# GLA and three RWKV pairs in one stage of a two-layer hybrid diffusion step, instead of two stages

## What was changed

The two mixer stages of a layer become one, without the barrier between them. Pair 1 takes GLA's working memory and banks 3 to 5, and each engine starts it once GLA's last output is written; pair 2 takes pair 0's memory and banks 0 to 2, once pair 0's output is written. Buffers are placed at chosen addresses (`Place`), the plain projections `P` stay allocated to the stage's end, and pair 1's buffers lie over them. The ada sets run in two groups: the first with two raw buffers, the second with three. The order of the calls on every engine is rewritten; what each call does is unchanged.

```diff
@@ a new class in build() @@
+        class Place:
+            def __init__(self, at):
+                self.at = at
+            def __call__(self, name, shape, dt=F32):
+                names[0] += 1
+                put = nc.alloc_sbuf_tensor_at(f"{name}_{names[0]}", shape, dt, offset=self.at)
+                self.at += (4 * math.prod(shape[1:]) + 31) // 32 * 32
...
@@ Pair.__init__, and Gla.__init__ in the same way @@
-            def __init__(self, scope, sems, lay, pr, banks, shared, PR, TG, AL, MO, shared_free=None):
+            def __init__(self, place, sems, lay, pr, banks, shared, PR, TG, AL, MO, shared_free=None):
-                self.XQ = sb(scope, "power_and_q", [128, 2, NCH, 2, C])
+                self.XQ = place("power_and_q", [128, 2, NCH, 2, C])
...
@@ the two stages become one @@
-        def gla_and_pair_stage(lay, P, PR, TG, AL, MO, sets, ada_first, ada_to, following):
-        def two_pairs_stage(lay, PR, TG, AL, MO, sets, ada_first, ada_to, following):
+        def mixers_stage(lay, bounds, P, PR, TG, AL, MO, sets, ada_first, ada_to, following):
+            floor, above, ceiling = bounds
+            with nc.Block() as block:
+                G_AT, B_AT = Place(above), Place(floor)
+                G = Gla(G_AT, SEMS[5:10], lay, (3, 4, 5), P, MO)
+                mod_row = G_AT("mod_row", [128, 1, 2, ADA_W // 2])
+                B = Pair(B_AT, SEMS[15:20], lay, 1, (3, 4, 5), 6, PR, TG, AL, MO)
+                size = B_AT.at - floor
+                assert B_AT.at <= G_AT.at - 2048 and G_AT.at + size <= ceiling
+                A_AT, C_AT = Place(ceiling - size), Place(ceiling - size)
+                A = Pair(A_AT, SEMS[0:5], lay, 0, (0, 1, 2), 6, PR, TG, AL, MO)
+                C = Pair(C_AT, SEMS[20:25], lay, 2, (0, 1, 2), 6, PR, TG, AL, MO)
+                B.shared_free, C.shared_free = (A.act_done, A.AC["s6_1"]), (B.act_done, B.AC["s6_1"])
+                half = sets // 2
+                C_RAW = Place(B_AT.at)
+                ADAS = (Ada(None, SEMS[10:15], 2, [7] * half, 1, None, mod_row),
+                        Ada(C_RAW, SEMS[26:32], 3, [7] * half, 1, None, PR[:, 0:2 * NP - 2:NP, 0:ADA_W // 2].unsqueeze(1)))
+                assert C_RAW.at <= A_AT.at - size
+                second = ada_first + half * ADA_J
+                bias_done = SEMS[25]
+                def ada(pe, s, kt):
+                    if s % 2 < half:
+                        before = s // 2 * half + s % 2
+                        if before and kt == 0:
+                            pe.wait_ge(bias_done, before)
+                        ADAS[s // 2].products(pe, 1)
...
+                def after_gla(eng):
+                    eng.wait_ge(G.dve_done, G.DV["out2"])
+                def after_first_pair(eng):
+                    eng.wait_ge(A.dve_done, A.DV["out"])
+                def ada_load(sp, g, a, b):
+                    ADAS[g].load(sp, (ada_first, second)[g], range(min(a, KT * half), min(b, KT * half)))
                 @block.sync
                 def _(sp):
                     G.sp_state_in(sp)
                     A.sp_state_in(sp)
-                    ADA.load(sp, ada_first)
-                    ADA.load_next(sp, following)
+                    ada_load(sp, 0, 2, 8)
                     G.sp_state_out(sp)
+                    ada_load(sp, 0, 8, 16)
+                    ADAS[0].load_next(sp, [(ada_slice(second, u), None) for u in range(2)])
+                    ADAS[1].loaded = list(ahead)
+                    after_gla(sp)
+                    B.sp_state_in(sp)
                     A.sp_state_out(sp)
+                    sp.wait_ge(ADAS[0].turned, half)
+                    ada_load(sp, 1, 2, 8)
+                    after_first_pair(sp)
+                    sp.wait_ge(A.load_done, 32)
+                    C.sp_state_in(sp)
+                    ada_load(sp, 1, 8, 16)
+                    ADAS[1].load_next(sp, following)
+                    B.sp_state_out(sp)
+                    C.sp_state_out(sp)
                     sp.wait_ge(G.load_done, 64)
-                    sp.wait_ge(A.load_done, 32)
+                    sp.wait_ge(B.load_done, 32)
+                    sp.wait_ge(C.load_done, 32)
                 @block.tensor
@@ the calls @@
-                    with ExitStack() as plain:
-                        P = sb(plain, "p", [128, N_PLAIN, PADT])
-                        mix_in_stage(lay, P, PR, TG, AL, MO, buffers, ada_units(ada_first))
-                        dense.close()
-                        gla_and_pair_stage(lay, P, PR, TG, AL, MO, sets_each, ada_first, ada_to, ada_units(ada_second))
-                    two_pairs_stage(lay, PR, TG, AL, MO, sets_each, ada_second, (ada_to + sets_each * ADA_J * ADA_T) % MOD_TILES,
-                                    weights(mix_out, lay * N_MIXO, 2048, 2))
+                    floor = (nc.sbuf_base + 31) // 32 * 32
+                    P = sb(mixer, "p", [128, N_PLAIN, PADT])
+                    above = (nc.sbuf_base + 31) // 32 * 32
+                    mix_in_stage(lay, P, PR, TG, AL, MO, buffers, ada_units(ada_first))
+                    dense.close()
+                    mixers_stage(lay, (floor, above, nc.sbuf_top), P, PR, TG, AL, MO, ADA_SETS[lay], ada_first, ADA_TO[lay],
+                                 weights(mix_out, lay * N_MIXO, 2048, 2))
                 dense = ExitStack()
                 buffers = split_buffers(dense)
                 ffn_stage(lay, 2, w2_in, w2_out, mix_out, buffers, weights(w1_in, (lay + 1) * N_IN, 2048) if lay + 1 < DEPTH else (), 0, MO)
```

More of the change, by code:

```diff
@@ L426, in load @@
             def load(self, sp, first, units=None):
-                for u in units or range(2, KT * self.sets):
+                for u in range(2, KT * self.sets) if units is None else units:
                     if u >= self.slots:
@@ L2362, in _ @@
                     G.pe_decay(pe, 0)
-                    ada_products(pe, 0, 0)
+                    ada(pe, 0, 0)
+                    ada(pe, 0, 1)
                     A.pe_gate_norm(pe)
@@ L2435, in _ @@
                     A.pe_u(pe, 1)
-                    ada_products(pe, 1, 7)
+                    B.pe_spread_k(pe)
+                    B.pe_bonus(pe)
+                    ada(pe, 1, 3)
                     A.pe_state(pe, 1)
                     A.pe_out(pe, 1)
-                    ada_turn(pe, 1)
+                    ada(pe, 1, 4)
+                    B.pe_nat(pe, 0)
                     A.pe_x(pe, 2)
+                    ada(pe, 1, 5)
                     A.pe_u(pe, 2)
+                    B.pe_nat(pe, 1)
@@ L2442, in _ @@
                     A.pe_state(pe, 2)
                     A.pe_out(pe, 2)
+                    B.pe_gram(pe, 0, 0)
                     A.pe_x(pe, 3)
+                    ada(pe, 1, 6)
                     A.pe_u(pe, 3)
+                    B.pe_gram(pe, 0, 1)
                     A.pe_state(pe, 3)
@@ L2448, in _ @@
                     A.pe_mean(pe)
+                    B.pe_gram(pe, 0, 2)
+                    ada(pe, 1, 7)
                     A.pe_var(pe)
+                    B.pe_gram(pe, 1, 0)
                     A.pe_spread_v(pe)
+                    ada_turn(pe, 1)
+                    B.pe_gram(pe, 1, 1)
+                    after_first_pair(pe)
+                    C.pe_low(pe)
+                    ada(pe, 2, 0)
+                    B.pe_gram(pe, 1, 2)
+                    ada(pe, 2, 1)
+                    C.pe_gate_norm(pe)
@@ new lines, in _ @@
+                    C.pe_turn_v(pe)
+                    B.pe_s1(pe, 0)
+                    B.pe_s1(pe, 1)
+                    B.pe_s2(pe, 0)
+                    C.pe_spread_k(pe)
+                    C.pe_bonus(pe)
+                    B.pe_s2(pe, 1)
+                    B.pe_s2q(pe, 0)
+                    ada(pe, 2, 2)
+                    ada(pe, 2, 3)
+                    B.pe_s2q(pe, 1)
+                    B.pe_s3(pe, 0)
+                    C.pe_nat(pe, 0)
+                    B.pe_s3q(pe, 0)
@@ new lines, in _ @@
+                    B.pe_s3(pe, 1)
+                    B.pe_s3q(pe, 1)
+                    ada(pe, 2, 4)
+                    B.pe_s4(pe, 0)
+                    C.pe_nat(pe, 1)
+                    B.pe_s4(pe, 1)
+                    B.pe_s5(pe, 0)
+                    ada(pe, 2, 5)
+                    C.pe_gram(pe, 0, 0)
+                    B.pe_s5(pe, 1)
+                    B.pe_s6(pe, 0)
+                    ada(pe, 2, 6)
+                    B.pe_s6(pe, 1)
+                    C.pe_gram(pe, 0, 1)
@@ new lines, in _ @@
+                    B.pe_s789(pe, 7, 0)
+                    B.pe_s789(pe, 7, 1)
+                    C.pe_gram(pe, 0, 2)
+                    B.pe_s789(pe, 8, 0)
+                    ada(pe, 2, 7)
+                    C.pe_gram(pe, 1, 0)
+                    B.pe_s789(pe, 8, 1)
+                    B.pe_s789(pe, 9, 0)
+                    C.pe_gram(pe, 1, 1)
+                    B.pe_s789(pe, 9, 1)
+                    ada_turn(pe, 2)
+                    C.pe_gram(pe, 1, 2)
```

(129 more changed lines are left out.)

571 lines of the change are left out of this document (172 added, 399 removed).

## What the kernel has to compute

```python
def _token_mix(h, lp, gla_s0, rw_s0, grid):
    p = (h @ lp['mix_w_in']).astype(jnp.float32)
    p_gla, p_hy, p_rw = _split(p, [GLA_COLS, HY_COLS, RW_COLS])
    o_gla, s_gla = _gla_mixer(p_gla, lp, gla_s0)
    o_hy = _hyena_mixer(p_hy, lp)
    o_rw, s_rw = _rwkv_mixer(p_rw, lp, rw_s0, grid)
    o = jnp.concatenate([o_gla, o_hy, o_rw], axis=-1).astype(h.dtype)
    return o @ lp['mix_w_out'], s_gla, s_rw

def _rwkv_direction(r, w, k, v, a, b, s0):
    def step(state, inp):
        r_t, w_t, k_t, v_t, a_t, b_t = inp
        sa = jnp.einsum('bhvk,bhk->bhv', state, a_t)
        state = (state * w_t[:, :, None, :] + sa[..., None] * b_t[:, :, None, :]
                 + v_t[..., None] * k_t[:, :, None, :])
        return state, jnp.einsum('bhvk,bhk->bhv', state, r_t)
    ...
```

## Baseline

| | us |
|---|---|
| median of 3 runs | 2000.77 (1998.07 to 2004.43) |
| span of the profiled execution | 2005.2 |
| TensorE busy / VectorE / ScalarE | 1905.7 / 1097.0 / 740.2 |
| mixer stages of layer 0 (472.4 to 714.9) | 242.5 |
| mixer stages of layer 1 (1445.0 to 1679.1) | 234.1 |

### One profiled run, no edit

One profiled execution on the slowest core, in us unless ns is written; L12 is line 12 of the kernel. 1 busy time (PEld: TensorE's weight loads), 2 busy tenths in 40 slices (PEclk: granted clock), 3 DMA queues, 4 the chain that ended last, 5 costly groups with the idle time before them and its releaser, 6 DMA issues. The chain is left out here.

```text
span 2005.2 us, 38663 instructions
## 1 busy us (share of the span) xinstructions
PE 1905.7 (95%) x16410; PEld 1746.0 (87%) x16410; DVE 1097.0 (55%) x1853; ACT 740.2 (37%) x1113; POOL 34.9 (2%) x64
## 2 busy tenths in 40 slices
PE   5999999998888999999999999999978799999998
PEld 3988999996655889999999999999848498999997
DVE  3544544865537466554455554476574656655533
ACT  4333333435224154333343333343441424433322
POOL 0000000000001000000000000000000100000000
PEclk8999999997989999999999999999979799999999
DMA  7766234423446233333343333342250401333342
GB/s 285 274 223 214 88 128 145 154 102 110 154 127 211 87 127 124 119 120 111 130 145 126 126 119 113 128 172 104 73 165 4 146 29 68 126 126 126 106 130 90
DMA packets 73336, 263.25 MB, mean 131 GB/s; under 512 B 9713, under 2 KB 11121, under 8 KB 57073
## 3 DMA queue, kind: packets, MB, share of 16 engines
q1 hardware_dynamic: 73200, 261.27, 38.3%
HBM read 259.08 MB, written 2.16 MB: 130 GB/s over the span
## 5 line engine op out<-in xcount | busy, mean ns | idle before, releaser
L160 PE MATMUL ps<-h_head,w_head 128*128 128x386 f32 x1824 | 623.6, 342 | 4.1 <-ACT h_head L293 2.1
L160 PE MATMUL ps<-h_head,w_rest 128*128 128x386 f32 x1824 | 619.0, 339 | 0.0
L160 PE MATMUL ps<-h_rest,w_head 128*128 128x386 f32 x1824 | 617.1, 338 | 0.0
L223 ACT ACTIVATE w_head<-w_raw 128x2048 fp32r<-128x2048 f32 (+1 forms) x176 | 303.0, 1722 | 605.4 <-PE ps L160 587.9
L226 DVE TENSOR_TENSOR w_rest<-w_raw,w_head 128x2048 fp32r<-128x2048 f32 (+1 forms) x176 | 360.8, 2050 | 210.0 <-ACT w_head L223 209.9
L160 PEld LDWEIGHTS ps<-h_head,w_head 128*128 128x128 f32 x1824 | 345.8, 190 | 23.1 <-issue 16.9
L160 PEld LDWEIGHTS ps<-h_head,w_rest 128*128 128x128 f32 x1824 | 345.8, 190 | 0.0
L160 PEld LDWEIGHTS ps<-h_rest,w_head 128*128 128x128 f32 x1824 | 342.8, 188 | 0.2
L160 PE MATMUL ps<-gu_head,w_head 128*128 128x384 f32 x832 | 278.4, 335 | 0.1
L160 PE MATMUL ps<-gu_head,w_rest 128*128 128x384 f32 x832 | 277.7, 334 | 0.0
L160 PE MATMUL ps<-gu_rest,w_head 128*128 128x384 f32 x832 | 277.7, 334 | 0.0
(11 more groups left out here) (300 smaller groups left out, 1817.5 us busy)
## 6 DMA issues: line engine op xcount, KB each, us to landing
w_raw<-in_w_in SPq DMA_DIRECT2D x88, 1024.0 KB, 4.9
w_raw<-in_w_out SPq DMA_DIRECT2D x64, 704.0 KB, 4.0
w_raw<-in_ada_w SPq DMA_DIRECT2D x41, 1024.0 KB, 6.3
ada_raw<-in_ada_w SPq DMA_DIRECT2D x31, 1024.0 KB, 6.7
w_raw<-in_mix_in SPq DMA_DIRECT2D x26, 1024.0 KB, 4.8
w_raw<-in_mix_out SPq DMA_DIRECT2D x8, 1024.0 KB, 4.9
hyena_const<-in_hconst SPq DMA_DIRECT2D x2, 1792.0 KB, 9.8
x<-in_x_in SPq DMA_DIRECT2D x1, 1536.0 KB, 12.1
```

The lines of the kernel that those rows point to most:

```text
L160: return nc.tensor.matmul(out, lhsT, rhs, start=start, stop=stop)
L223: return nc.scalar.activation(self.HI[src], self.RAW[src], ACT.Copy)
```

## Expected

TensorE bounds the mixers; only idle and lower-clock time can be won. Pair 0's end 7 us later, pair 2's chain 19 shorter: -12 and about -11 us, 1 to 2 a layer added; in all 26 us, 1975 us, range 1955 to 1994.

## On the chip

Change in run time: -1.7%.

The changed kernel takes 1970.84 us (1969.21 to 1975.78), the kernel before on the same chip 2002.6 us (1998.07 to 2012.82, four executions); the ratio is 0.983, with a 95% interval of 0.980 to 0.986. Run again beside the experiments it took 1973.38 us, ratio 0.9845 (0.9816 to 0.9873). So the change makes it 31 to 34 us faster. Executions of one kernel differ: in 27 more of the kernel before the time ran from 1997 to 2012 us and the mean granted clock from 0.976 to 0.960. A stage time read from one execution therefore carries some us of scatter.

A forecast was written before the change was run, and what follows sets the result against it.

The forecast's parts named there:

- What bounds the mixers: Both mixer stages of each layer: TensorE has the most work, which stays; its 61.8 us idle and lower-clock time can be won.
- Pair 2's chain: Mixers, from pair 0's output to the stage's end: 103 us instead of 122.1, so 19 us less in layer 0.
- The three pieces of the 103 us: Pair 2 after pair 0's output: front 47 us, inverse about 25, states and norm 31.
- 1 to 2 us a layer: Pair 2's front: amount added because it no longer shares VectorE with a second front.
- Pair 0's end: Mixers: perhaps 7 us later, as GLA must end before pair 0's state steps and pair 1's front sits between them.
- The clock at the seam: Opening of the two pairs behind pair 0: 18.8 us of matmuls at mean clock 0.57, 8.1 us more than at full clock.
- the idle and slow time at the seam: Around the removed barrier: 5.6 us idle in pair 0's ending chain and 8.1 us in the opening, together 13.7 us per layer.
- The rival: Pair 2, queued behind pair 1, takes the old 122.1 us after pair 0 8 us late: about 2017 us; slower's chance 0.10.

## Review

### Why the prediction was right in its direction and size, and where a step of it missed

**What bounds the mixers.** The prediction said that TensorE has the most work there, that the work stays, and that only its idle time and its time at the lower clock can be won. That held: over the two layers its idle time fell from 61.8 to 51.8 us and its busy time, with the same matmuls, from 414.8 to 393.2 us. The whole gain of 31.7 us in the profile lies between the first instruction of the mixers and the stage behind them. These are figures of one execution each.

**The main cause.** The pairs run staggered: pair 1's front lies in pair 0's states, pair 2's front in pair 1's inverse. In a kernel with the same merged stage, but with each pair's start held until pair 0 was done and pairs 1 and 2 in the old order, the time was 1993.56 us against 1973.38 us for the changed one on the same chip: 20 us of the 31. The rest, 12 to 15 us, was there already when only the first stage got its new order and the barrier stayed (1994.38 us, ratio 0.9926). For the barrier itself no gain is shown: taking it out of that kernel gave ratios of 0.9906 and, in a second measurement, 0.9942, one below and one above 0.9926.

**Waits or clock.** How much of the 20 us is idle time and how much is time at the lower clock is open. One pair of executions divides them into 14.6 us of idle time and 5.5 of busy time, another, 23.8 us apart, into 9.6 and 14.2. A third reading comes from 27 executions of the kernel before: a straight line through them (correlation -0.74) has 0.72 us less for each 0.001 more of mean granted clock. The changed kernel's mean is 0.9855, that of the kernel with the pairs in turn 0.9758, so by that line, as an estimate, 7 of the 20 us are clock; a line through executions does not show which is the cause. For the whole change, from a mean of 0.9676 to 0.9855, the same estimate gives 13 of 31 us.

The steps of the chain, in us from the mixers' first VectorE instruction: pair 0's first state copy, its first output row, and the start of the next stage, read from VectorE's timelines of one execution each:

| kernel | layer 0: states, output, end | layer 1: states, output, end |
|---|---|---|
| before | 92.8, 119.6, 243.0 | 91.5, 116.8, 234.5 |
| first stage reordered, barrier kept | 87.5, 117.5, 242.1 | 82.4, 104.2, 222.3 |
| one stage, pairs in turn (second profile) | 86.8, 115.9, 237.6 | 85.2, 106.7, 225.3 |
| changed | 86.4, 122.7, 227.2 | 85.2, 121.2, 218.6 |

**Pair 2's chain.** The prediction took the part from pair 0's output to the end to be 103 us long instead of 122, 19 us less. It is 104.5 us in layer 0 and 97.4 in layer 1, where it was 123.4 and 117.7: 18.9 and 20.3 us less. The reason given, one front and one inverse where there had been two, is borne out by the kernel with the pairs in turn: without the stagger the same part takes 121.7 and 118.6 us. The three pieces of the 103 us came out too. TensorE's rows of pair 2's first inverse product and of its first state step in layer 0 of the changed kernel are

```profile
...
643.56 0.91 PE L160 MATMUL ps<-sig_w,power_and_q 64*64 64x64 f32 x24
...
667.38 0.68 PE L160 MATMUL ps<-state_t,ar_identity 64*64 64x64 f32 x16
...
```

and with pair 0's output at 595.16 and the next stage at 699.7 that makes a front of 48.4 us, an inverse of 23.8 and 32.3 for states and norm, where 47, 25 and 31 had been predicted. The prediction also added 1 to 2 us a layer because the front no longer shares VectorE with a second front. From pair 0's output to the first inverse product it is 48.4 us in layer 0 where it was 47.8, and 45.7 in layer 1 where it was 47.1, so that term came in one layer only: the front now runs beside pair 1's inverse.

**Pair 0's end, the step that missed.** The prediction let pair 0 end 7 us later, because GLA must be done before pair 0's state steps and pair 1's front sits between them. It ended 3.1 and 4.4 us later. The second half of the reason was sound and even too small: from its first state copy to its output pair 0 now takes 36.3 and 36.0 us instead of 26.8 and 25.3. The first half had the wrong sign. With GLA moved forward the states did not come later, they came sooner, by 6.4 and 6.3 us in the table. The 6.4 us of layer 0 are in part scatter. The kernel with fillers in the tail has the old kernel's code up to that point, and its first state copy came 87.9 us after its start at 472.45 (first row below), against 92.8 in the kernel before (second row, start 472.36):

```profile
...
560.32 0.42 DVE L1943 COPY bk<-ps 128x256 f32<-128x256 f32 x1 [0.22 <-PE ps L160]
...
```

```profile
...
565.13 0.42 DVE L1943 COPY bk<-ps 128x256 f32<-128x256 f32 x1 [0.22 <-PE ps L160]
...
591.97 0.29 DVE L1980 TENSOR_TENSOR mixer_out<-power,bonus 128x128 f32<-128x128 f32 x1
...
```

Three executions with the old order give 87.9 to 92.8 us in layer 0 and 89.9 to 91.5 in layer 1, five with the new order 86.0 to 87.5 and 82.4 to 88.7. By the means the states come 3 us sooner in layer 0 and 6 in layer 1. That is a term the sum did not have. In the two profiles it accounts for the difference between the 26 us forecast and the 31.7 measured: pair 0's end came 7.5 us later over both layers where 14 had been allowed.

**Why the new order of the first stage helps.** In layer 1 the first stage before ran from 30 to 60 us at a mean clock of 0.63, with TensorE busy for 23.1 us of the 30. Its longest wait there, 3.7 us, was for the last copy of pair 0's keys: the VectorE product ahead of that copy stood in the queue behind two of GLA's state updates. The new order puts it ahead of them, and the clock in the same stretch is 0.94. That this one move is the reason was not run by itself; with only the ada products moved the clock there was 0.82. Over both layers this order took 15.2 us off TensorE's busy time and nothing off its idle time, between one execution of each. Moving the ada products alone gave nothing (2006.96 us, ratio 1.0008), although TensorE had waited 8.1 us for their weights in layer 0 and then waited 3.3: those waits were not what set the time.

**The clock at the seam.** The prediction priced the opening of the two pairs at 8.1 us above its length at full clock. The trace before shows how it came about (span, TensorE busy, its weight loads, VectorE, ScalarE, GpSimd, clock):

```profile
...
584.00:586.00 2.00, 1.41 (x13) 0.61 (x10) 0.00 (x0) 0.49 (x1) 0.00 (x0) 0.82 0.03 7
586.00:588.00 2.00, 0.79 (x7) 0.20 (x6) 1.18 (x2) 0.52 (x1) 0.00 (x0) 0.50 0.00 0
...
594.00:596.00 2.00, 2.00 (x9) 1.24 (x6) 0.00 (x0) 1.97 (x4) 2.00 (x4) 0.50 0.34 72
...
608.00:610.00 2.00, 2.00 (x18) 1.12 (x16) 0.77 (x2) 1.95 (x4) 0.04 (x1) 0.70 0.44 80
...
```

TensorE was busy for 1.4 us or less of every 2 us from 582 to 594 us, and the granted clock went from 1.00 to 0.50 (2.4 to 1.2 GHz) at about 585 us; it stayed at 0.50 to 609 us. The Trainium skill says in "TensorE: Matmul & The Clock Gate", Part 1, that the throttled state is the default and that activity releases it. The trace agrees in the fall, which came when TensorE had little to do; it agrees less in the release, as the clock was still 0.50 at 608 us with TensorE counted as busy without a gap since 594. In the changed kernel the clock is 1.00 throughout that stretch.

But the 8.1 us is not a price that a higher clock alone pays back. Filler matmuls held the clock at 1.00 through pair 0's tail, yet it fell to 0.50 at about 596 us inside the opening, whose mean was 0.77. VectorE took up the first Gram product 3.4 us sooner, the stage was 1.3 us shorter, and the kernel was no faster (ratio 1.0024). So the thin tail is not the only thing that lowers the clock there. The opening also waits for ScalarE, busy 18.6 of 19.9 us there before, and for VectorE. That the idle and slow time at the seam, 5.6 and 8.1 us, together lies near the 16 us gained a layer proves nothing for that account, since in layer 1 much of the gain was made earlier in the first stage.

**The rival.** Had pair 2, behind pair 1 on every queue, taken the old 122 us, the kernel would have been slower. It did not: its front, queued between pair 1's steps on VectorE, took no longer than the old front of two pairs. What stays open is how much of the clock's share in the stagger could be had without it, and whether GLA's order needs the new places of the ada products.

### What to carry to other kernels

Where a chain with a light tail is followed by the same chain again, start the next front inside the tail as soon as its memory and banks are free, even if the tail gets longer: here the tail grew by 10 us and the chain behind it shrank by 19. The length of TensorE's waits in a stretch is not what removing them is worth: moving the products that waited 8.1 us for weights gave nothing, while the new order of the two chains in the first stage gave 12 to 15 us. And read busy and idle time of TensorE apart, since a gain in busy time with the same matmuls points to the clock, but in more than one execution: the same step gave 5.5 us of busy time in one pair of traces and 14.2 in another.

### What the runs showed of the hardware that was not expected

TensorE counted as busy without a gap from 594 to 608 us in the kernel before, on products that use only 32 or 64 rows or columns of the array, and its clock stayed at 0.50 for all of that time. With fillers in pair 0's tail the clock was 1.00 when the same products began, and it fell to 0.50 at about 596 us; TensorE had counted as busy for 2.00 of the 2 us from 592 and 1.29 of the next 2. In the changed kernel the same products, mixed with pair 1's Gram products and ada products, ran at 1.00. Whether the size of the products, their order or the work before them makes the difference, no run here separates.

The same kernel on the same chip took 1997 us in one execution and 2012 us in another, with mean granted clocks of 0.976 and 0.961. In 27 executions the time fell by 0.72 us for each 0.001 of clock.

Filling TensorE's waits with constant matmuls gave the slowest kernel of all, 2027.47 us, though its mean granted clock was 0.976 to 0.986 and that of the kernel before 0.960 to 0.976: the granted clock says how fast matmuls run, not whether they are wanted.
